# Setup of a decoder layer in four channel groups, with TensorE summing half of each modulation unit, and 64 modulation units read in the merges

### What does this kernel compute?

```python
c_act = jax.nn.silu(c)
mod = c_act @ w_ada + b_ada                     # (2048) x (2048, 6*2048)
shift1, scale1, gate1, shift2, scale2, gate2 = jnp.split(mod[:, None, :], 6, axis=-1)
u = x * (1 + scale1) + shift1
(cb, cc, ch, gq, gk, gv, gz, gb, ga, fq, fk, fv, ff, ma, mb, mc) = jnp.split(u @ w_in, split_points, axis=-1)
y_a = short_conv_branch(cb, cc, ch, conv_w)
y_b = gated_deltanet_branch(gq, gk, gv, gz, gb, ga, ...)   # gb, ga: 32 columns each
y_c = forgetting_attention_branch(fq, fk, fv, ff, fox_f_bias)   # ff: 16 columns
merged = sigmoid(ma) * (y_a @ w_branch_a) + sigmoid(mb) * (y_b @ w_branch_b) + sigmoid(mc) * (y_c @ w_branch_c)
x = layer_norm(ALPHA * x + gate1 * (merged @ w_o), ln1_g, ln1_b)
u = x * (1 + scale2) + shift2
h = jnp.square(jax.nn.relu(u @ w_ff1))
x = layer_norm(ALPHA * x + gate2 * (h @ w_ff2), ln2_g, ln2_b)
```

### Which lines change?

- ScalarE does the silu of c right behind its first transfer, ahead of the others.
- The 64 modulation units of setup come in four groups: chunk n of shift1, then chunk n of scale1. After each group, two units of the first job (GQ) are loaded. VectorE sums the first k tile of a modulation unit into `macc`; TensorE sums the second, with the raw tile as weights and the column of `c_act` as moving data, into the same PSUM columns.
- The turning of x, which stood ahead of the columns of setup, stands between the second chunk's units.
- Each group's four k tiles of u are formed once its modulation is there, and TensorE does these tiles of the small columns and of the first job, within the next group's modulation units.
- The logarithms and running sums of the small columns stand in the first pass, between its slots.
- Each pass takes 16 modulation units instead of 32. The last 64 (eight chunks) are read in the merges, one after every third unit, and the merges are unrolled.

The diff, cut to its core:

```diff
 MAIN_UNITS = len(MAIN_JOBS) * UPJ
-MODS = (NMOD - NMOD_FIRST) // NCH
+MODS = 2
+MMODS = NMOD - NMOD_FIRST - MODS * NCH
 MAIN_RAW = MAIN_UNITS + MODS * UPJ
 
-MOD_AFTER = (5, 7, 9, 11, 13, 15, 18, 21, 24, 45, 46, 47, 48, 49, 50, 51,
-             52, 53, 54, 55, 57, 59, 60, 61, 66, 67, 69, 70, 72, 74, 75, 76)
+MOD_AFTER = (5, 7, 9, 11, 13, 15, 18, 21, 45, 47, 49, 51, 53, 55, 57, 60)
+MERGES = 3 * NCH
+MERGE_UNITS = MERGES * 2 * UPJ
+MERGE_STEP = MERGE_UNITS // (MMODS * UPJ)
+MERGE_COLUMNS = MERGE_STEP * UPJ * UK
+
 
 R_MAIN = NMOD_FIRST * UPJ
 R_MERGE = R_MAIN + NCH * MAIN_RAW
-R_OUT = R_MERGE + 3 * NCH * 2 * UPJ
+R_OUT = R_MERGE + MERGE_UNITS + MMODS * UPJ
 R_FF = R_OUT + NCH * UPJ
 J_MERGE = NCH * len(MAIN_JOBS)
 J_OUT = J_MERGE + 3 * NCH * 2
...
 AT_KS, AT_FK = 100, 108
-AT_SCORES, AT_YB, AT_PROB, AT_YC, AT_CC, AT_CH, AT_MOD3 = 114, 122, 132, 136, 139, 146, 155
+AT_SCORES, AT_YB, AT_PROB, AT_YC, AT_CC, AT_CH = 114, 122, 132, 136, 139, 146
 SLOTS = 2 * MAIN_UNITS
+BETA_UNIT = 24
+AT_SMALL, AT_SUMS, AT_HEADS = KT + 1, 28, 36
+
+
+def first_units():
+
+    for n in range(NMOD_FIRST):
+        g, half = divmod(n, 2)
+        for m in range(UPJ):
+            if half == 0 and g and m == UPJ // 2:
+                for u in range(FIRST_W):
+                    yield "w", FIRST_W * (g - 1) + u, 0
+            yield "m", n, m
+    for u in range(FIRST_W):
+        yield "w", FIRST_W * (FIRST_GROUPS - 1) + u, 0
+
+
+FIRST = tuple(first_units())
+FIRST_AT = {f: r for r, f in enumerate(FIRST)}
+FIRST_MODS = tuple(m for m in range(len(MOD_AFTER)) if MOD_AFTER[m] < UPJ)
+
...
+
+
+def merge_mod_after(u):
+
+    if u == LEAD:
+        return 0
+    return u // MERGE_STEP if LEAD < u < MERGE_UNITS and u % MERGE_STEP == MERGE_STEP - 1 else None
+
+
+def merge_place(u):
+
+    return u + sum(merge_mod_after(v) is not None for v in range(u))
...
+                if isinstance(r, int) and RAWS <= r < len(FIRST) + RAWS:
+                    kind, n, m = FIRST[r - RAWS]
+                    if kind == "m":
+                        sp.wait_ge(N["raw_summed"].sem, n * UPJ + m + 1)
...
             act.dma_start(rows[0:KT, 4, :], c[0].rearrange("(r p) -> r p", p=P)).then_inc(c_in.sem, 16)
+            o.begin(0, 80)
+            act.wait_ge(N["c_turned_in"].sem, 1)
+            activate(c_act[:, :], bank[1][:, 0:KT], ACT.Silu, "c_made", 1)
             act.dma_start(x_sb[:, :, :], x[0].rearrange("(m p) n -> p m n", p=P)).then_inc(x_in.sem, 16)
...
+            for group in range(FIRST_GROUPS):
+                act.wait_ge(N["mod_first"].sem, group + 1)
+                for g in (2 * group, 2 * group + 1):
+                    k = 2 * g
+                    activate(uT[:, k, :], uT[:, k, :], ACT.Identity, "u_even", g + 1,
+                             scale=mod[:, KT + k:KT + k + 1], bias=mod[:, k:k + 1])
+                for g in (2 * group, 2 * group + 1):
+                    act.wait_ge(N["u_odd"].sem, g + 1)
+                    act.wait_ge(N["u_even"].sem, g + 1)
+                    activate(u_hi[:, 2 * g:2 * g + 2, :], uT[:, 2 * g:2 * g + 2, :], ACT.Copy, "u_hi_made", g + 1)
+                for u in range(FIRST_W * group, FIRST_W * (group + 1)):
+                    r = FIRST_AT["w", u, 0]
+                    hi_unit(u, u, 16 * (r // RAWS + 1), r)
             o.end()
...
+                        if place is merge_place:
+                            m = merge_mod_after(u)
+                            if m is not None:
+                                n = m // UPJ
+                                if m % UPJ == 0 and n >= 2:
+                                    dve.wait_ge(N["mcol_full"].sem, n - 1)
+                                rl += 1
+                                mod_unit(m % UPJ, 16 * ((raw0 + rl) // RAWS + 1), rl, macc[:, n % 2, :])
+                                if m % UPJ == UPJ - 1:
+                                    dve.sem_inc(N["macc_full"].sem, 1)
...
+            def first_unit(n, m):
+
+                r = FIRST_AT["m", n, m]
+                into, k = macc[:, n % 2, :], UK * m
+                src = raw[:, r % RAWS, 0, :]
+                dve.wait_ge(raw_ready[r % RAWS].sem, 16 * (r // RAWS + 1))
+                if m == 0:
+                    if n >= 2:
+                        dve.wait_ge(N["mcol_first"].sem, n - 1)
+                    ts(into, src, c_act[:, k:k + 1], None, ALU.mult)
+                else:
+                    stt(into, src, c_act[:, k:k + 1], into, ALU.mult, ALU.add)
+                o.after()
+                dve.sem_inc(raw_free.sem, 1)
+                if m == UPJ - 1:
                     dve.sem_inc(N["macc_first"].sem, 1)
+
+            def first_u(group):
+
+                dve.wait_ge(N["mcol_first"].sem, 2 * group + 2)
+                dve.wait_ge(N["rows_in"].sem, 1)
+                k = BPC * group
+                b = bank[1 - group % 2]
+                tt(mod[:, k:k + BPC], b[:, KT:KT + BPC], bada[:, k:k + BPC], ALU.add)
+                stt(mod[:, KT + k:KT + k + BPC], b[:, KT + BPC:KT + 2 * BPC], 1.0, bada[:, KT + k:KT + k + BPC], ALU.add, ALU.add)
+                o.after()
+                dve.sem_inc(N["mod_first"].sem, 1)
+                dve.wait_ge(N["x_copied"].sem, 2 * group + 2)
+                for g in (2 * group, 2 * group + 1):
+                    k = 2 * g + 1
+                    ts(uT[:, k, :], uT[:, k, :], mod[:, KT + k:KT + k + 1], mod[:, k:k + 1], ALU.mult, ALU.add, name="u_odd", k=g + 1)
+
+            def first_lo(group):
+
+                for g in (2 * group, 2 * group + 1):
+                    dve.wait_ge(N["u_hi_made"].sem, g + 1)
+                    tt(u_lo[:, 2 * g:2 * g + 2, :], uT[:, 2 * g:2 * g + 2, :], u_hi[:, 2 * g:2 * g + 2, :], ALU.subtract, "u_lo_made", g + 1)
+
+            for kind, n, m in FIRST:
+                if kind == "m":
+                    first_unit(n, m)
+                    if n and n % 2 == 0 and m < 2:
+                        (first_u, first_lo)[m](n // 2 - 1)
+                else:
+                    if n == UPJ - FIRST_W:
+                        first_u(FIRST_GROUPS - 1)
+                        first_lo(FIRST_GROUPS - 1)
+                    lo_unit(n, n, FIRST_AT[kind, n, m])
+            o.end()
...
+            def first_unit(n, m):
+
+                r = FIRST_AT["m", n, m]
+                k = UK * m + 1
+                at = KT + n % 2 * BPC
+                pe.wait_ge(raw_ready[r % RAWS].sem, 16 * (r // RAWS + 1))
+                for b in range(BPC):
+                    last = mm(bank[1 - n // 2 % 2][:, at + b:at + b + 1], raw[:, r % RAWS, 1, b * P:(b + 1) * P], c_act[:, k:k + 1],
+                              n % 2 == m == b == 0, False)
+                last.then_inc(N["raw_summed"].sem, 1)
+
+            def first_columns(n):
+
+                at = KT + n % 2 * BPC
+                pe.wait_ge(N["macc_first"].sem, n + 1)
+                for b in range(BPC):
+                    last = mm(bank[1 - n // 2 % 2][:, at + b:at + b + 1], macc[:, n % 2, b * P:(b + 1) * P], ones[:, 0:1],
+                              False, n % 2 == 1 and b == BPC - 1)
+                last.then_inc(N["mcol_first"].sem, 1)
+
+            first_count = [0]
+            first_slot = slots(0, MAIN_UNITS, 0, first_count, lambda job, s: (u_hi, u_lo))
+
+            def first_job(group):
+
+                if group == 0:
+                    pe.wait_ge(ws_in.sem, 32)
+                for g in (2 * group, 2 * group + 1):
+                    for k in (2 * g, 2 * g + 1):
+                        pe.wait_ge(N["u_odd" if k % 2 else "u_even"].sem, g + 1)
+                        for m in range(MT):
+                            last = mm(bank[2 + m][:, 0:NSM], uT[:, k, m * P:(m + 1) * P], ws[:, k, :], k == 0, k == KT - 1)
+                    if g == KT // 2 - 1:
+                        last.then_inc(N["small_done"].sem, 1)
+                    pe.wait_ge(N["u_lo_made"].sem, g + 1)
+                    first_slot(UK)
 
             pe.wait_ge(N["masks_made"].sem, 1)
             pe.wait_ge(N["c_made"].sem, 1)
             for n in range(NMOD_FIRST):
+                group = n // 2
+                if n % 2 == 0 and group == 1:
+                    pe.wait_ge(N["rows_in"].sem, 1)
+                if n % 2 == 0 and group >= 2:
+                    pe.wait_ge(N["mod_first"].sem, group - 1)
+                for m in range(UPJ):
+                    first_unit(n, m)
+                    if n == 1:
+                        turn_x(m)
+                        if m == 3:
+                            turn_rows()
+                    if n % 2 == 0 and group and m == 5:
+                        first_job(group - 1)
+                first_columns(n)
+            first_job(FIRST_GROUPS - 1)
+
...
+                if i == 0:
+                    to(AT_SUMS)
+                    small_sums()
...
+            next_slot = slots(0, MERGE_UNITS, J_MERGE * UPJ, count, merge_left)
+            for n in range(MMODS):
```

(183 more changed lines are left out.)

291 lines of the change are left out of this document (114 added, 177 removed).

### What did one profiled run look like?

How to read it: one execution, slowest core, us unless ns; L and a number is a source line. 1 busy time by engine, 2 the same in 40 slices (tenths; PEclk the granted TensorE clock), 3 DMA queues, 4 the chain that set the end, 5 groups by cost and what they waited for, 6 DMA issues and landing times. The chain is left out here.

```text
span 2695.0 us, 35913 instructions
## 1 busy us (share of the span) xinstructions
PE 2520.8 (94%) x12042; PEld 2103.8 (78%) x12042; DVE 1759.1 (65%) x2354; ACT 1183.6 (44%) x1457; POOL 84.1 (3%) x89
## 2 busy tenths in 40 slices
PE   2189999999999999999999999999999999999997
PEld 1177888788787888788788888887778888888885
DVE  6867777788777777787644545555575645546556
ACT  0046354643446353635444444444454354453443
POOL 0001010011001010101000000000000000000000
PEclk7579999999999999999999999999999999999998
DMA  8856667655776577666665665666545665656655
GB/s 279 295 159 197 183 185 254 220 180 185 235 252 186 181 221 243 189 199 199 208 194 187 195 196 178 206 192 218 187 148 185 198 184 191 191 185 194 188 188 178
DMA packets 300972, 541.34 MB, mean 201 GB/s; under 512 B 39200, under 2 KB 44832, under 8 KB 299552
## 3 DMA queue, kind: packets, MB, share of 16 engines
q1 hardware_dynamic: 270928, 523.83, 61.2%
q10 hardware_dynamic: 29904, 15.71, 2.0%
HBM read 536.26 MB, written 3.21 MB: 200 GB/s over the span
## 5 line engine op out<-in xcount | busy, mean ns | idle before, releaser
L962 DVE TENSOR_TENSOR w_lo<-raw,w_hi 128x1024 fp32r<-128x1024 f32 x803 | 985.8, 1228 | 747.9 <-ACT w_hi L531 701.3
L531 ACT ACTIVATE w_hi<-raw 128x1024 fp32r<-128x1024 f32 x803 | 847.2, 1060 | 1182.4 <-PE acc L1463 836.3
L1463 PE MATMUL acc<-w_hi,u_hi 128*128 128x512 f32 x2176 | 871.5, 401 | 13.2 <-DVE w_lo L962 12.4
L1463 PE MATMUL acc<-w_hi,u_lo 128*128 128x512 f32 x2176 | 853.2, 392 | 0.0
L1463 PE MATMUL acc<-w_lo,u_hi 128*128 128x512 f32 x2176 | 852.5, 392 | 0.0
L1463 PEld LDWEIGHTS acc<-w_hi,u_hi 128*128 128x128 f32 x2176 | 412.0, 189 | 107.0 <-DVE w_lo L962 25.4
L1463 PEld LDWEIGHTS acc<-w_hi,u_lo 128*128 128x128 f32 x2176 | 411.2, 189 | 88.3
L1463 PEld LDWEIGHTS acc<-w_lo,u_hi 128*128 128x128 f32 x2176 | 412.3, 189 | 81.3 <-issue 1.0
L1463 PE MATMUL acc<-w_hi,z_hi 128*128 128x512 f32 x1024 | 398.8, 390 | 0.0
L1463 PE MATMUL acc<-w_hi,z_lo 128*128 128x512 f32 x1024 | 398.4, 389 | 0.0
L1463 PE MATMUL acc<-w_lo,z_hi 128*128 128x512 f32 x1024 | 398.4, 389 | 0.0
(11 more groups left out here) (235 smaller groups left out, 1445.2 us busy)
## 6 DMA issues: line engine op xcount, KB each, us to landing
raw<-in_w_in SPq DMA_DIRECT2D x416, 512.0 KB, 4.4
raw<-in_w_ff SPq DMA_DIRECT2D x259, 512.0 KB, 4.2
raw<-in_w_ada SPq DMA_DIRECT2D x192, 512.0 KB, 4.6
raw<-in_w_branch_a SPq DMA_DIRECT2D x32, 512.0 KB, 4.8
raw<-in_w_branch_b SPq DMA_DIRECT2D x32, 512.0 KB, 4.7
raw<-in_w_branch_c SPq DMA_DIRECT2D x32, 512.0 KB, 4.7
raw<-in_w_o SPq DMA_DIRECT2D x32, 512.0 KB, 4.8
IT<-decay_d ACTq DMA_DIRECT2D x8, 512.0 KB, 7.4
```

Of the source, the lines that this page charges most:

```text
L531: a.activation(w_hi[:, u % PARTS, :, :], raw[:, rl % RAWS, :, :], ACT.Copy).then_inc(hi_ready.sem, 1)
L962: v.tensor_tensor(w_lo[:, u % PARTS, :, :], raw[:, rl % RAWS, :, :], w_hi[:, u % PARTS, :, :], ALU.subtract).then_inc(lo_ready.sem, 1)
L1463: return t_.matmul(dst, lhsT, rhs, start=start, stop=stop)
```

### How long did it take before?

| what | value |
|---|---|
| time, median of 3 runs | 2696.36 us (2693.47 to 2699.96) |
| time of the profiled execution / its span | 2696.93 us / 2695.0 us |
| TensorE matmul busy | 2520.8 us (94%), 12042 instructions |
| VectorE busy | 1759.1 us (65%), 2354 instructions |
| ScalarE busy | 1183.6 us (44%), 1457 instructions |
| transfers | 541.34 MB, mean 201 GB/s |
| mean granted TensorE clock | 0.965 of full speed |

### What happened to the run time?

The kernel needs nearly the same time, 0.48% less.

The kernel after the change takes 2680.63 us (median of 5 runs, 2678.58 to 2682.63); the kernel before, in the runs beside it, 2693.47 us. The ratio is 0.9952 with a 95% interval of 0.9929 to 0.9975: 12.8 us less, where 23 were forecast.

A forecast was written before the change was run, and what follows sets the result against it. TensorE was taken to bound the kernel from about 160 us on. Setup's 27 us gain, less 4 us for small sums and about 2 for delayed low parts, gave net -21 to -25: 2673 us, range 2652 to 2690.

The forecast's parts named there:

- The first sum was to start earlier: Start of setup: the first modulation unit's sum, at 18.58 us before, no longer waits; loads run from 1 us on.
- loading was to become the limit of setup: Setup: VectorE's part is halved, so 72 loads at 1.7 us, 122 us, set the pace; with other transfers, near 132.
- setup to gain 27 us: Setup: the first job ends near 156 us instead of 183.5, a gain of 27 us.
- the tail of setup: End of setup, after 144 us: columns 1.87 us, u and its parts about 4, two units of the first job 6.
- The forecast had the first job done near 156 us: End of setup after the change: loading, time lost over groups and the tail bring the first job's end near 156 us.
- 144 were forecast: Setup ahead of its tail: loads end near 132 us, plus 12 us lost over three groups, gives 144.
- forecast at 183.5: First job's end before the change: 160.70 + 8 x 2.6 + 2 us for the slow clock = 183.5.
- TensorE's blocks of the first job: Setup: small columns and two units a group, 10 us or so, hold raw buffers; four cover 7 us; 12 us lost.
- The small sums: First pass: 4 us given back on TensorE, about 2 us more where tiny VectorE operations delay low parts.
- The four passes were to gain about nothing: Main passes: they lose as much VectorE work as the merges take on, and gain about nothing.
- The merges were to have room for the 64 units at no cost: Merges: TensorE busy 380.07 of 385 us, VectorE 225; 1.5 us more of VectorE in three units (7.8 us) fits.
- The way to slower that was named: Setup and merges: half-clock blocks stop the ring 10 us a group, w_lo starves 64 times by 0.3 us; 2705 us; slower 0.05.

### Why the prediction's time held and its reasons did not

The main cause of the measured 12.8 us is one that the forecast left at zero: taking 16 of the 32 modulation units out of each pass relieves VectorE there. In the traces the passes took 36.1 us less, and the rest of the kernel gave 20 of it back. With the move of the 64 units alone, the kernel took 2662.23 us against 2693.15 (31 us less); with the setup and the small sums alone it took 2707.55 us (14 us more). That the time fell into the range is luck: the forecast was 34 us too good in setup and small sums, 7 too good in the merges and 36 too poor in the passes, and these errors nearly cancelled.

1. The first sum was to start earlier, since the silu no longer waits behind ScalarE's transfers. Right: it starts at 5.05 us instead of 18.58.

2. With VectorE's part halved, loading was to become the limit of setup, and setup to gain 27 us. This is the step that failed. The other half of the sums had gone to TensorE, and its price was left out: per unit four one-column float32 matmuls with a full 128x128 weight load each, 1.72 us at the lower clock, as much as the 1.70 us that a whole unit had cost before. For the 64 units that is 103.8 us, in order with the turning of x (8.8 us), the columns of `macc` (12.6), the small columns (12.0) and the first job (about 30); TensorE was busy 160 of the 187 us up to the first job's end, and 136 of the 150 us from 30 to 180 us. The row to see it on was there: the columns of `macc`, eight records in 1.87 us. They are four matmuls, the same number as a unit needs, and the forecast used the row only for the tail of setup. Setup thus ended where it had ended before: the first job's output was taken at 188.60 us, before at 187.51. With the sums given back to VectorE, and the groups left as they are, it was taken at 154.58 us and the kernel took 2648.18 us, 32.5 us less. The forecast had the first job done near 156 us, so its sum comes close for that kernel, though not term by term: the last modulation sum ended at 137.8 us where 144 were forecast, and the tail behind it took 16.8 us where 12 were. The starting point was sound: before, TensorE's last matmul of the first job ended at 184.6 us, forecast at 183.5.

3. TensorE's blocks of the first job (two units of it after each group), at the lower clock, were to hold the raw buffers and cost 12 us. Only half of the mechanism is there. In the changed kernel the loads fall to 64 GB/s during such a block, because TensorE's half of the sums stands behind it and holds the modulation units' raw buffers. With the same blocks and all sums on VectorE the loads ran at 308 GB/s during a block and at 291 to 295 over 40 us, so the blocks alone don't stop the loads.

4. The small sums (the running sums of the small columns, now in the first pass) were to cost 4 us on TensorE and VectorE's tiny operations 2. Mis-sized: 12.2 us. The sums themselves took 4.7 us (211.5 to 216.2), near the 4 forecast; the missing term is the wait. TensorE stood 7.1 us in front of them until VectorE had made the logarithms behind its first convolution. In that wait the granted clock fell (1.00 from 200 to 206 us, 0.54 from 206 to 212), so that an operation of the sums took 0.61 us where 0.38 was to be had, and nine big matmuls behind them ran at the lower clock too (0.63 us each instead of 0.39). With the logarithms made ahead of the convolution the stretch shrank by only 3.7 us, as TensorE then waited 4.2 us for a low part.

5. The four passes were to gain about nothing from giving up 16 units each. The second failure, and the one that decided the sign. A pass had taken 288 us (290.1, 287.8 and 286.2 for the last three) with VectorE busy 222 us, 77% on average, which looked like room. But 15 of the 32 modulation units stood within the 17 weight units from 45 to 61, and 8 more behind them. There VectorE needs 1.23 us for the low part and 2 x 0.75 for the sums, 2.73 us, ahead of its other work, and TensorE needs 2.7 us for a unit's twelve matmuls, which start 0.23 us apart (the forecast had 2.6). From that place to the end of a pass TensorE waited 3.5, 2.5 and 2.4 us before, for low parts and other results of VectorE, and not at all after; this half of the pass gave 7.4 of the 8.6 us by which a pass shrank, to 279.4 us.

   The 8.6 us are 3.0 of idle time (5.1 us a pass before, 2.1 after), 1.9 of one-column matmuls moved away (0.95 us for each of two chunks) and 3.7 in which TensorE was busy longer with the same matmuls. The clock explains a part of the 3.7: before, it stood at 0.50 for 6.8 us in the second and again in the third pass, behind waits of 1.55 to 1.8 us, and in the fourth it never fell; after, it never fell in any of the three. Half of 6.8 us in two passes of three is 2.3 us a pass, an estimate. What the rest is, 2.3 us in the fourth pass with the clock at 1.00 in both kernels, stays open. The cause within is VectorE's work and not the number of loads: with all units loaded in the passes, but half of their VectorE work left out, the last three passes took 279.1 to 280.4 us at 217 GB/s, and the kernel 2662.2 us against 2691.42.

6. The merges were to have room for the 64 units at no cost. Right for VectorE and the loads (TensorE's idle time there went from 14.2 to 11.7 us), but the stretch became 6.7 us longer: the eight chunks' one-column matmuls moved with the units, 64 records and 7.6 us, a term that the forecast left out. It is the same work that the passes lost (four passes by 1.9 us), so that over the kernel it nets to nothing.

The way to slower that was named, TensorE at half clock with its blocks of the first job stopping the loads while the merges starve, was not it: TensorE did run at half clock for most of setup, but what held setup was the half of the sums on TensorE, and the merges didn't starve.

### What carries over to other kernels?

When work moves from one engine to another, price it on the receiving engine from a row of the same shape, count how many records one operation leaves, and use the clock which that stretch has; a sum that only subtracts from the engine relieved is half a sum. A mean busy share of 77% doesn't show that an engine has room: look at the stretch where its extra work lies densest, for here the gain was nearly all in the half of the pass with 23 of the 32 units. A wait can cost again in clock: behind waits of 1.55 to 1.8 us TensorE ran at 0.50 for 3.4 to 10 us. Before a change of several parts is kept, run each part alone: here one part was worth 31 us and another took 14 of it back.

### What did the runs show of the hardware?

- One-column matmuls didn't bring the granted clock up, though they filled TensorE: from 120 to 130 us it was busy 10.00 of 10 us with 49 of them and the granted clock stood at 0.50; it rose each time within the 128x512 matmuls of the first job (to 1.00 in the 4 us from 112) and fell once they had ended at 115.6 (0.72 in the 4 us from 116, 0.50 from 120), while TensorE went on without a gap.
- Such a matmul costs 0.22 us a record at 1.2 GHz and 0.12 us at 2.4 GHz (13.79 us for 64, 1.84 us for 16). The weight loads took the same time: in those 10 us from 120 on they were busy 10.00 us too, with 48 records.
- In the changed kernel the profile's record of the clock begins at 70 us, and windows ahead of that show a granted clock of 1.00, while the one-column matmuls ran at the pace of 0.50 (8 in 1.86 us from 13 us on). At 70 us the pace changed, from 0.63 to 0.39 us for a 128x512 matmul. The pace of a known instruction tells the clock where the record has no entry yet. The Trainium skill, "TensorE: Matmul & The Clock Gate", part 1 on the clock gate, says that the throttled state is the default and activity releases it; by that rule the kernel starts at 1.2 GHz, and the pace in this trace agrees. Not every activity did release it: the one-column matmuls above filled TensorE for 10.00 of 10 us at 0.50.
